# Norms of the first two token segments from the transposed x, and a new order of the loads

### Which function is being tuned?

```python
def _rmsnorm(x, w):
    x32 = x.astype(jnp.float32)
    y = x32 * lax.rsqrt(jnp.mean(x32 * x32, axis=-1, keepdims=True) + RMS_EPS)
    return (y * w.astype(jnp.float32)).astype(x.dtype)

h = _rmsnorm(x, norm1_w[l])
p = h @ w_in[l]                       # 1024 -> 3360 columns
ps = _token_shift(p[..., :D_SHIFTED], mu_shift[l])
r, k, v, xw, xa, xg = jnp.split(ps, split_pts, axis=-1)
# RWKV-7 scans of 8 heads over the 2048 tokens, forward and backward
# short gated convolution on the other columns
x = x + jnp.concatenate([o_rwkv, o_conv], axis=-1) @ w_out[l]
x = x + _swiglu(_rmsnorm(x, norm2_w[l]), w_gate[l], w_up[l], w_down[l])
return _rmsnorm(x, norm_f_w)
```

### What was edited?

For segments 0 and 1 the rows of x are no longer loaded. ScalarE squares the transposed x, PE multiplies the squares with a matrix of ones (float32, accumulated over the eight k tiles, so that each partition holds every token's sum), ScalarE takes the root, and VectorE the reciprocal. The halo tokens get their norms in the same way. Segment 1's transposed x is staged in the scan's KB buffers, so that it can load beside segment 0's. From segment 2 on the norms come from rows as before, in pieces of 256 KB, with one pass of ScalarE over 1024 elements where there were two of 512, and segment 2's squares stand in slots 7 and 9. The masks and the identity are waited for later. The weights of R in the last segment get their high half from VectorE instead of ScalarE.

```diff
...
@@ -271,22 +272,37 @@
             eng.wait_ge(ready, k // PER_SEG + 1)
...
-        def wait_spread(eng, n):
-            if n >= 2:
-                eng.wait_ge(sm_done, small_index(n - 2, 0, "spread") + 1)
+        SCALE_AT, HIGH_AT, LOW_AT, SUM_AT = (0, 0, 1, 2, 3, 4, 7, 9), (1, 4, 7, 10), (2, 6, 9, 11), (4, 10)
+        def first_sums(n):
+            return pg[n][:, :, :, :].rearrange("p x u c -> p (x u c)")[:, 0:OWN + HALO * (1 - n)]
+        def wait_x(eng, n, q):
+            if n == 1:
+                eng.wait_ge(second_in[q], 16)
             else:
-                eng.wait_ge(spread_done, n + 1)
+                eng.wait_ge(xs_in[q], 16 * max(n, 1))
+        def spread_raw(n):
+            return spread[:, 0:OWN + HALO * (1 - n)]
         def part(q):
             return slice(KQ * q, KQ * q + KQ)
+        def staged_part(n, q):
+            if n != 1:
+                return xs[:, part(q)]
+            pair = KB[q // 2][:, :, :, :, :].rearrange("p x e u c -> p (x e u c)").rearrange("p (k t) -> p k t", k=4)
+            return pair[:, KQ * (q % 2):KQ * (q % 2) + KQ]
+        def summed_at(n, c):
+            return SUM_AT[c] if n > 2 else 7 + 2 * c
         def inner(n, half):
...
@@ -306,53 +322,79 @@
...
-            def load_rows(n):
-                after(sp, squared, 4 * n)
-                for c in range(2):
-                    row = n * OWN + c * P
-                    sp.dma_start(xr[:, c, :], d["x"][row:row + P, :]).then_inc(xr_in, 16)
+            def load_rows(n, c, half):
+                after(sp, squared, 2 * (n - 3) + c + 1)
+                if n == 2:
+                    sp.wait_ge(first_summed, 2)
+                row, at = n * OWN + c * P, slice(D // 2 * half, D // 2 * half + D // 2)
+                sp.dma_start(xr[:, c, at], d["x"][row:row + P, at]).then_inc(xr_in[c], 16)
             def load_x(n, q):
-                after(sp, h_lo_done, 4 * (n - 1) + q + 1)
-                sp.dma_start(xs[:, part(q), :], d["xT"][n][:, part(q), :]).then_inc(xs_in[q], 16)
+                if n >= 2:
+                    sp.wait_ge(h_lo_done, (0 if n == 2 else 4 * (n - 1)) + q + 1)
+                sp.dma_start(staged_part(n, q), d["xT"][n][:, part(q), :]).then_inc((second_in if n == 1 else xs_in)[q], 16)
             def load_lora(s):
                 sp.wait_ge(lw_lo_done, s)
                 sp.dma_start(whole(lst), d["lora"][s]).then_inc(lst_in, 16)
-            sp.dma_start(edge_r, d["x"][XT * P:XT * P + HALO, :]).then_inc(edge_in, 16)
-            load_rows(0)
-            sp.dma_start(whole(idn), d["ident"]).then_inc(wn_in, 16)
+            def load_first(j):
+                sp.dma_start(wst[j], d["w_in"][j]).then_inc(w_in[j], 16)
+            load_x(0, 0)
+            load_x(0, 1)
+            sp.dma_start(whole(edge_x), d["edge_x"]).then_inc(edge_in, 16)
             sp.dma_start(whole(wn), d["norm1_w"]).then_inc(wn_in, 16)
-            sp.dma_start(whole(edge_x), d["edge_x"]).then_inc(edge_in, 16)
-            for q in range(2):
-                load_x(0, q)
-            sp.dma_start(wst[0], d["w_in"][0]).then_inc(w_in[0], 16)
-            for q in range(2, 4):
-                load_x(0, q)
+            load_x(0, 2)
+            load_x(0, 3)
+            load_first(0)
             sp.dma_start(whole(chan), d["chan"]).then_inc(par_in, 16)
             sp.dma_start(whole(par), d["par"]).then_inc(par_in, 16)
+            load_first(1)
+            for q in range(4):
+                load_x(1, q)
+            load_first(2)
             sp.dma_start(whole(lst), d["lora"][0]).then_inc(lst_in, 16)
-            for j in range(1, 3):
-                sp.dma_start(wst[j], d["w_in"][j]).then_inc(w_in[j], 16)
-            load_rows(1)
-            for j in range(3, NF):
-                sp.dma_start(wst[j], d["w_in"][j]).then_inc(w_in[j], 16)
+            load_first(3)
+            load_first(4)
             for dst, src in consts:
                 sp.dma_start(whole(dst), d[src]).then_inc(const_in, 16)
+            sp.dma_start(whole(idn), d["ident"]).then_inc(idn_in, 16)
+            load_w(5)
+            load_w(6)
+            for c in range(2):
+                for half in range(2):
+                    load_rows(2, c, half)
+            load_w(7)
+            load_w(8)
+            load_lora(1)
             for q in range(4):
-                load_x(1, q)
-                load_w(NF + q)
-            load_lora(1)
-            load_rows(2)
+                load_x(2, q)
+            for dst, src in zip(b.masks, ("maskA", "maskL", "maskF")):
+                sp.dma_start(whole(dst), d[src]).then_inc(mask_in, 16)
             for s in range(2, NSET):
-                for q in range(4):
-                    if s < NSEG:
-                        load_x(s, q)
-                    if q == 1:
-                        load_lora(s)
-                    if q == 2 and s + 1 < NSEG:
-                        load_rows(s + 1)
+                if s == NSET - 1:
+                    load_lora(s)
+                    break
+                if s > 2:
+                    load_x(s, 0)
+                    if s < FAR:
+                        load_rows(s + 1, 0, 0)
+                    load_x(s, 1)
+                    if s < FAR:
+                        load_rows(s + 1, 0, 1)
+                load_lora(s)
+                if s > 2:
+                    load_x(s, 2)
+                    if s < FAR:
+                        load_rows(s + 1, 1, 0)
+                    load_x(s, 3)
+                    if s < FAR:
+                        load_rows(s + 1, 1, 1)
+                else:
+                    for c in range(2):
+                        for half in range(2):
+                            load_rows(3, c, half)
             sp.wait_ge(exps, 2 * NSTEP)
             sp.wait_ge(decayed_done, 3 * NSTEP)
...
@@ -371,35 +413,23 @@
...
-                pool.wait_ge(squared, 4 * n + 4)
-                after(pool, rooted, 2 * n)
-                nc.gpsimd.tensor_tensor(var[:, :], sums[:, :, 0], sums[:, :, 1], ALU.add).then_inc(sums_read, 1)
-                pool.wait_ge(sums_read, n + 1)
-                inverse_root(P, 2)
-                if n:
-                    wait_spread(pool, n - 1)
+                pool.wait_ge(squared, 2 * (n - 2) + 2)
+                after(pool, rooted, 2 * (n - 2))
+                nc.gpsimd.tensor_scalar(var[:, :], sums[:, :], 1.0 / D, RMS_EPS, ALU.mult, ALU.add).then_inc(sums_read, 1)
+                pool.wait_ge(sums_read, n - 1)
+                own.link(nc.gpsimd.tensor_tensor(root[:, :], var[:, :], power[:, 0:1].broadcast_to((P, 2)), ALU.pow))
+                own.link(nc.gpsimd.tensor_tensor(step[:, :], root[:, :], root[:, :], ALU.mult))
+                own.link(nc.gpsimd.tensor_tensor(step[:, :], step[:, :], var[:, :], ALU.mult))
+                own.link(nc.gpsimd.tensor_scalar(step[:, :], step[:, :], -0.5, 1.5, ALU.mult, ALU.add))
+                own.link(nc.gpsimd.tensor_tensor(root[:, :], root[:, :], step[:, :], ALU.mult))
+                if n > 2:
+                    pool.wait_ge(sm_done, small_index(n - 3, 0, "spread") + 1)
...
@@ -408,13 +438,10 @@
...
-            pool.wait_ge(wn_in, 32)
-            edge_roots()
-            roots(0)
             pool.wait_ge(edges_done, 1)
             place_edges(0)
             place_edges(1)
-            roots(1)
+            pool.wait_ge(idn_in, 16)
             for n in range(2, NSEG):
                 roots(n)
...
@@ -487,8 +509,6 @@
                         projected(s, NS - 1)
             def early(s, i):
-                if s == FAR and R_AT - 3 <= i < R_AT - 3 + HP:
-                    split_r(i - R_AT + 3)
                 if i in RAW_AT:
                     projected(s, RAW_AT.index(i))
...
@@ -529,24 +549,36 @@
             def squares(n, c):
-                if c == 0:
-                    act.wait_ge(xr_in, 32 * (n + 1))
-                    after(act, sums_read, n)
-                at = xr[:, c // 2, 512 * (c % 2):512 * (c % 2) + 512]
-                nc.scalar.activation(at, at, ACT.Square, accum_out=sums[:, c // 2, c % 2:c % 2 + 1]).then_inc(squared, 1)
+                act.wait_ge(xr_in[c], 32 * (n - 1))
+                after(act, sums_read, n - 2)
+                nc.scalar.activation(xr[:, c, :], xr[:, c, :], ACT.Square, accum_out=sums[:, c:c + 1]).then_inc(squared, 1)
+            def first_squares(n, q):
+                wait_x(act, n, q)
+                if n:
+                    act.wait_ge(first_summed, 1)
+                nc.scalar.activation(squares_t[:, part(q), :], staged_part(n, q), ACT.Square).then_inc(first_squared, 1)
+            def first_roots(n):
+                act.wait_ge(first_summed, n + 1)
+                if n:
+                    act.wait_ge(scaled, KT)
+                nc.scalar.activation(spread_raw(n), first_sums(n), ACT.Sqrt, scale=1.0 / D, bias=eps[:, 0:1]).then_inc(first_rooted, 1)
             def high_h(n, q):
                 act.wait_ge(scaled, KT * n + KQ * (q + 1))
```

(159 more changed lines are left out.)

### What does the profiler show before the change?

How to read it: one execution, slowest core, us unless ns; L and a number is a source line. 1 busy time by engine, 2 the same in 40 slices (tenths; PEclk the granted TensorE clock), 3 DMA queues, 4 the chain that set the end, 5 groups by cost and what they waited for, 6 DMA issues and landing times. The chain is left out here.

```text
span 920.7 us, 33124 instructions; the slowest of 8 cores (906.4 to 920.7 us)
## 1 busy us (share of the span) xinstructions
PE 801.7 (87%) x14770; PEld 640.9 (70%) x14770; DVE 619.5 (67%) x1032; ACT 565.5 (61%) x1077; POOL 36.2 (4%) x104
## 2 busy tenths in 40 slices
PE   0489779989989989999998758999887799999996
PEld 0367567877777878778786647888775377777774
DVE  2566658778878887888876656766453866665554
ACT  3378467878777888877877744446235654444442
POOL 3201010010100100100000000000000000000000
PEclk9789789999999999999999877999888989999999
DMA  8803020020210200100002203310204375555621
GB/s 237 268 27 92 14 82 15 14 83 14 44 54 18 80 27 14 38 3 15 3 4 94 70 8 101 95 70 4 94 3 155 144 274 206 206 206 206 206 93 46
DMA packets 22540, 78.87 MB, mean 86 GB/s; under 512 B 3280, under 2 KB 3792, under 8 KB 19584
## 3 DMA queue, kind: packets, MB, share of 16 engines
q1 hardware_dynamic: 22400, 76.76, 25.2%
HBM read 75.70 MB, written 1.05 MB: 83 GB/s over the span
## 5 line engine op out<-in xcount | busy, mean ns | idle before, releaser
L987 PE MATMUL far_proj<-all_hT,far_w_hi 128*128 128x258 f16 x1216 | 217.9, 280 | 17.3 <-ACT far_wa L427 8.0
L987 PE MATMUL far_proj<-all_hT,far_w_lo 128*128 128x258 f16 x608 | 169.4, 279 | 0.0
L427 ACT ACTIVATE far_GV<-far_pg 128x512 f16<-128x512 f32 x154 | 84.7, 600 | 87.7 <-PE far_pg L133 87.6
L987 PEld LDWEIGHTS far_proj<-all_hT,far_w_hi 128*128 128x128 f16 x1216 | 111.0, 100 | 37.0 <-ACT far_wa L427 8.3
L987 PEld LDWEIGHTS far_proj<-all_hT,far_w_lo 128*128 128x128 f16 x608 | 59.9, 99 | 12.9 <-issue 2.8
L884 DVE TENSOR_TENSOR far_X<-far_pg,scan_maskL 128x512 f16<-128x512 f32 x70 | 48.0, 686 | 26.8 <-PE far_pg L133 26.5
L1342 ACT ACTIVATE own_GV<-own_pg 128x512 f16<-128x512 f32 x44 | 24.1, 595 | 47.8 <-PE own_pg L133 47.8
L2204 ACT ACTIVATE ffn_sig<-ffn_g 128x256 f32<-128x256 f32 x22 | 8.4, 383 | 72.6 <-PE ffn_u L2268 72.6
L133 PEld LDWEIGHTS far_pg<-far_GV,far_Nh 64*64 64x64 f16 x1344 | 34.7, 110 | 22.7 <-issue 18.2
L133 PE MATMUL far_pg<-far_GV,far_Nh 64*64 64x64 f16 x1344 | 43.8, 196 | 5.1 <-ACT far_GV L427 4.5
L133 PE MATMUL far_pg<-far_X,far_GV 64*64 64x64 f16 x1120 | 31.3, 195 | 11.1 <-DVE far_X L884 8.5
(11 more groups left out here) (343 smaller groups left out, 2293.6 us busy)
## 6 DMA issues: line engine op xcount, KB each, us to landing
all_arrays<-w_in SPq DMA_DIRECT2D x23, 512.0 KB, 6.1
all_arrays<-x SPq DMA_DIRECT2D x16, 512.0 KB, 7.2
all_arrays<-xT SPq DMA_DIRECT2D x32, 256.0 KB, 3.4
all_ffn_st_gu<-w_gu SPq DMA_DIRECT2D x8, 1024.0 KB, 6.0
all_arrays<-w_gu SPq DMA_DIRECT2D x7, 1024.0 KB, 6.0
ffn_st_gu<-w_gu SPq DMA_DIRECT2D x7, 1024.0 KB, 6.0
all_ffn_st_d<-w_down SPq DMA_DIRECT2D x8, 512.0 KB, 6.6
all_arrays<-w_down SPq DMA_DIRECT2D x7, 512.0 KB, 7.4
```

The lines of the kernel that those rows point to most:

```text
L427: nc.scalar.activation(dst, src, ACT.Copy, scale=scale).then_inc(sem, 1)
L987: ins = nc.tensor.matmul(proj[n % 2][:, 0:SEGW], w[:, place, k, :], hT[s % 2][:, h, k, :], start=(k == 0 and t == 0), stop=(k == KT - 1 an ...
```

### How fast was the old version?

| | before |
|---|---|
| median of three runs | 920.92 us (920.21 to 926.94) |
| profiled execution, its time | 922.48 us |
| its span on core 2, the slowest (others 906.4 to 914.8) | 920.7 us |
| PE / VectorE / ScalarE busy in the span | 801.7 / 619.5 / 565.5 us |
| granted TensorE clock, mean over the span | 0.950 |
| load of a ScalarE table at the start, one | 1.28 us |
| DMA 0:40 us, share of 16 engines in stretches of 5 or 10 us | 0.49, 0.98, 0.94, 1.02, 1.00, 0.94, 0.96 |

### What was expected?

PE nearly fills the slots after 50.5 us, so head savings should reach the end: 2.5 + 5.5 + 8 + 1.5 = 17.5 us, less 1.5, net 16. Predicted 905 us, range 898 to 913.

### Did it help?

Change in run time: +2.0%.

The changed kernel took 940.57 and 940.62 us against 920.57 us before: a ratio of 1.0203, 95% interval 1.0124 to 1.0282. It is 2% slower, where 905 us and faster by over 1% were predicted.

The account below looks back on a forecast made before the run.

Parts of the forecast that it names:

- putting segment 2's squares several slots later: At the start: with 2 MB of rows out of the queue's head, segment 2's squares come later, so PE's 8.05 us wait vanishes.
- The contrary case that the prediction named: Late pieces, scan waits refilling freed time and VectorE's added work leave only 4 us: 917 us; within 1% given 0.12.
- A microsecond saved before 50.5 us arrives at the end: After 50.5 us PE nearly fills the chain of slots (19.53 of 20 us), so time saved earlier shortens the whole run.
- The 8.05 wait should vanish: PE's idle time before 50.53 us, while ScalarE stands for segment 2's rows landing at 47.6, disappears: 8 us saved.
- The first projection 2.5 us earlier: PE's first projection, at 23.34 us before, starts near 21, with squares and sums done near 14: 2.5 us saved.
- the second gap 5.5 shorter: PE's 9.45 us idle before the second segment's diag plus 1.22 of spread becomes about 5 us of sums: 5.5 saved.
- 1.5 us because PE no longer cools: PE no longer cools while waiting, so half-clock matmuls after 50.53 us shrink: 1.5 us saved.
- The sum: Savings at the head, 2.5 + 5.5 + 8 + 1.5, total 17.5 us; net 16 after taking off 1.5.
- R's split on VectorE: Four more operations of about 1 us on an engine 77% busy; part of 1.5 us taken off, with late weights and a table load.

### Why was the prediction wrong?

**The main cause.** The change moves the last squares of every segment's rows, from segment 3 on, from slot 9 to slot 10 of twelve. PE's spread of the norms stands in slot 11, and between the squares and it lies a root and a diag on POOL that takes 4.3 us. In five segments PE therefore stands, 25.7 us in all on the slowest core, and runs the next 5 us at 1.2 GHz (the granted clock is 0.50 to 0.55 in each of the five stretches behind the waits). With that one number put back the changed kernel took 904.9 us instead of 940.6, and its mean span was 36.0 us shorter (899.2 against 935.2), 7.2 us for each segment. With that one number put into the kernel before, it took 957.31 us instead of 920.39.

**The step that failed.** The prediction read the new slots as putting segment 2's squares several slots later, which is true of that segment and harmless. The same line of the change moved the squares of segments 3 to 7, and the prediction put this at nothing: it never set them against the slot of their spread. The trace of the kernel before had the slack ready, here on core 2:

```profile
312.43 0.19 ACT L536 ACTIVATION_READ_ACCUMULATOR all_arrays<-all_arrays 128x1 f32 x1
...
315.20 1.84 POOL L404 TENSOR_SCALAR far_diag<-all_ident,far_root 128x128 f32<-128x128 f32 x2
...
318.80 0.71 PE L1021 MATMUL far_small<-far_diag,far_full 128*128 128x128 f32 x4
```

The squares ended at 312.62, the diag at 317.04, and PE came for it at 318.80: 1.76 us of slack. It was the same 1.76 us on all eight cores in the last two of the five segments, and 1.76 to 6.8 us in the first three. A slot lasts about 5 us (six of them to a step of 30.4), so the move had to make PE wait. The wait was longer than a slot less the slack: in the changed kernel the squares ended 0.4 to 1.1 us after PE had come, so that all of POOL's work became a wait, of 4.2 to 5.5 us. The contrary case that the prediction named (late pieces, refilled waits, VectorE's added work) was another mechanism and went only to 917.

**"A microsecond saved before 50.5 us arrives at the end": not contradicted, but not shown alone.** With the slot put back, the kernel reached the point that stood at 50.53 on core 2 before 6.0 us earlier in the mean of the cores (41.4 against 47.4), the first R (one instruction of each scan step) 9.9 earlier (119.4 against 129.3), the twelfth 13.1 (449.6 against 462.7), and the mean span was 12.3 shorter (899.2 against 911.5). Nothing was lost on the way, but a second gain came on top. In the kernel as it was changed, the saving did not arrive.

**"The 8.05 wait should vanish": wrong.** ScalarE no longer waits for rows, but it still has to make the high half of segment 1's h before it may read the finished projection. That h now waits for VectorE, which takes up the reciprocal (1.75 us) only at 37.78 on the slowest core, behind the low halves of two weight tiles and of the LoRA's weights, though the root of the segment's sums was ready at 32.87. PE waited 6.40 us on every core. And before, only the slowest core of the profile stood 8.05 us; the eight stood 2.4 to 8.05, in the mean 5.1. So the term of 8 us was worth nothing: in the mean of the cores the wait grew by 1.3 us. That wait on a late DMA, read on the slowest core, was the worst of eight.

**The first projection 2.5 us earlier, the second gap 5.5 shorter: too large.** On core 0 the first went from 24.64 to 23.25, 1.4 earlier. The sums of the segment's own tokens were done at 13.96, as predicted, but those of the halo took until 15.65 and the reciprocal 1.85 us. PE was free of the second segment's spread by 32.20 instead of 37.85 there, 5.7 earlier, of which the gap is 4.3.

**1.5 us because PE no longer cools: wrong.** It stood 6.40 us, and came back at 42.75 on core 0 with 0.42 us for a matmul that takes 0.27 at full clock.

**The sum.** It put the head's gain at 17.5 us; it was 6.7 us by the end of that wait. Yet the kernel with the slot put back took 904.9 us, what the prediction gave for the change. That is luck in the terms. In the profiled executions the mean span is 12.3 us shorter: 6.0 come from the head, and beside the rest runs a fall of PE's unexplained idle time from 9.1 to 4.1 us a core, which the prediction did not name. Over all runs of the two kernels measured side by side the mean span fell by 15.0 us (from 913.2 to 898.2), so one execution of each kernel does not account for all of the gain. Rows in pieces of 256 KB are a part of it: alone in the kernel before they gave a ratio of 0.9965 (0.9939 to 0.9990).

**R's split on VectorE** takes 0.69 us a pass, not about 1, and putting it back on ScalarE in the kernel with the slot put back gave 904.5 us in a single run: no cost that shows, and no gain.

### What carries over to other kernels?

When a diff changes a table of slots, set every entry against the slot of its consumer on the other engine, for all iterations and not only for the first: here one slot later in a twelve-slot loop cost more than the whole head had gained. A producer chain over three engines needs its length in slack (4.3 us of POOL here), and a PE wait of 5 us was paid again in part, by some 2 us at half clock. The slack has to be read in every iteration: on core 2 of the kernel before it ran from 1.76 to 6.7 us. A saving in the head should be read on all cores too, and traced through the next in-order instruction of the engine that was waiting: what it waited for next was here no less late in the mean (6.4 us against 5.1).

### What did the runs show of the hardware that was not expected?

PE stood idle in the middle of a phase with every operand ready, marked "issue", up to 4.0 us at a time in the kernel before and 4.8 in the one with the slot put back and the rows whole. On core 2 of the kernel before it shows as 3.83 us at 130.05 ahead of a matmul of the same run of sixteen, while the rows and the transposed x were landing (DMA share 0.79 in 122:126 and 0.66 in 126:130):

```profile
130.05 0.42 PE L133 MATMUL far_pg<-far_GV,far_X 64*64 64x64 f16 x8 [3.83 <-issue]
```

Such time amounts to 9.1 us a core before, 2.4 in the changed kernel and 3.2 to 5.7 in the four variants counted, from one profiled execution of each. It coincides with bursts of large loads, and the page lists a DMA queue of instructions (117 packets, 1.92 MB in the kernel before), so a late fetch of instructions behind data is a possible reason. No run here separates that, and it stays open.
